# Two more weight slots for experts beyond their own capacity, and another order of places in a block of an MoE encoder layer

## The diff under test

The order of the places in a block is new. Places beyond the ranks get two more slots, 8 and 9, where the rows of the shared expert lie until they have been added (step 6); the two slots are open from step 7, up to five steps before the end. Slot 7 may hold a place up to three steps before the end instead of six. The gate diagonals used to lie over the shared rows and were made one per step, with their gates, from step 16; now they lie where slots 8 and 9 were, so that only the gates are taken there and the diagonals are made ten per step in four late steps, once those slots are done with. Not shown below: `strict` and `row_of` have other addresses, and three semaphores of the loads of the modulation rows have become one.

```diff
...
@@ -59,9 +60,8 @@
 assert most_beyond() <= N_OVER
-BLOCK = (("rank", 0), ("rank", 4), ("over", 0), ("rank", 3), ("over", 1), ("over", 2), ("rank", 1), ("rank", 7),
-         ("over", 3), ("rank", 2), ("rank", 6), ("rank", 5), ("over", 4), ("over", 5))
-N_BLOCKS = 8
+BLOCK = (("over", 3), ("over", 4), ("over", 1), ("rank", 4), ("rank", 2), ("rank", 5), ("over", 2), ("over", 5),
+         ("rank", 3), ("rank", 0), ("rank", 1), ("rank", 7), ("over", 0), ("rank", 6))
@@ -86,11 +86,12 @@
 SHARED_AT, GATES_AT = 2, 16
-RANK_SLOTS, OVER_SLOTS = (0, 1, 2, 3, 7), (4, 5, 6)
-FIRST_FREE = {1: -5, 2: -4, 3: -3, 7: -2, 0: -1, 4: -3, 5: -2, 6: -1}
-SLOT7_END = N_STEPS - 6
+RANK_SLOTS, OVER_SLOTS = (0, 1, 2, 3, 7), (4, 5, 6, 8, 9)
+ADDED_AT = SHARED_AT + 5
+FIRST_FREE = {1: -5, 2: -4, 3: -3, 7: -2, 0: -1, 4: -3, 5: -2, 6: -1, 8: ADDED_AT, 9: ADDED_AT}
+SLOT_END = {7: N_STEPS - 3, 8: N_STEPS - 5, 9: N_STEPS - 5}
@@ -99,7 +100,7 @@
     for i, (kind, _, first) in enumerate(PLACES):
         last = (first + PLACE_OF.count(i) - 1) // 4
-        among = [s for s in (RANK_SLOTS if kind == "rank" else OVER_SLOTS) if s != 7 or last < SLOT7_END]
+        among = [s for s in (RANK_SLOTS if kind == "rank" else OVER_SLOTS) if last < SLOT_END.get(s, N_STEPS)]
         s = min(among, key=lambda n: free[n])
         slot_for[i] = (s, loads[s], holds[s])
@@ -107,6 +108,10 @@
+DIAG_AT = max((PLACES[SLOT_LAST[s]][2]) // 4 for s in (8, 9)) + 1
+assert DIAG_AT + 4 <= N_STEPS
 END_ORDER = (4, 0, 1, 2, 3)
@@ -451,12 +456,14 @@
         h2_t = at("h2_t", [P, KD, NT], after("h2_rows"))
         sh_rows = at("sh_rows", [P, 5, D], L0)
-        diag = at("diag", [P, 4, TOP_K, P], L0)
+        slot8 = at("slot8", [P, WIDE], after("x_got"))
+        slot9 = at("slot9", [P, WIDE], after("slot8"))
+        diag = at("diag", [P, 4, TOP_K, P], places["slot8"][0])
         diag_s = at("diag_s", [P, TOP_K // 2, N_SAMPLE], after("diag"))
-        assert places["diag_s"][1] <= places["sh_rows"][1]
-        slot4 = at("slot4", [P, WIDE], places["h2_t"][0])
+        assert places["diag_s"][1] <= places["slot9"][1]
+        slot4 = at("slot4", [P, WIDE], after("slot9"))
         slot5 = at("slot5", [P, WIDE], after("slot4"))
         slot0 = at("slot0", [P, WIDE], after("slot5"))
...
@@ -539,9 +544,11 @@
         by_64 = at("by_64", [P, N_EXPERTS], after("ones_bf"), BF16, 2)
         minus_no = at("minus_no", [1, N_EXPERTS], after("by_64"), BF16, 2)
-        assert places["minus_no"][1] <= places["xt"][1]
+        row_of = at("row_of", [N_EXPERTS, P], after("minus_no"))
+        strict = at("strict", [P, NT], places["sg"][0], BF16, 2)
+        assert places["strict"][1] <= places["hid"][1] and places["row_of"][1] <= places["xt"][1]
         assert max(b for _, b in places.values()) <= nc.sbuf_usable_end
-        slots = [slot0, slot1, slot2, slot3, slot4, slot5, slot6, slot7]
+        slots = [slot0, slot1, slot2, slot3, slot4, slot5, slot6, slot7, slot8, slot9]
...
@@ -807,6 +813,8 @@
                 eng.wait_ge(wo_added, 10)
                 eng.wait_ge(h2_ready, 5)
+            elif n in (8, 9):
+                eng.wait_ge(shared_added, 2)
         def out_bank(i):
...
@@ -1195,7 +1203,7 @@
             pool.wait_ge(idx_w_ready, 1)
             for n in over_places:
-                if SLOT_FOR[n][2] is None:
+                if SLOT_FOR[n][2] is None and FIRST_FREE[SLOT_FOR[n][0]] < 0:
                     load_over(n)
             for i in range(1, N_STEPS + 1):
@@ -1203,7 +1211,8 @@
                         gather(n)
                 for n in over_places:
-                    if SLOT_FOR[n][2] is not None and last_step_of(SLOT_FOR[n][2]) == i - 1:
+                    s, _, last = SLOT_FOR[n]
+                    if i - 1 == (FIRST_FREE[s] if last is None else last_step_of(last)):
                         load_over(n)
                 scatter(i - 1)
...
@@ -2578,9 +2585,9 @@
                 chain(v.tensor_tensor(sh_rows[0:n, t, :], sh_rows[0:n, t, :], g2_shared[stream(t)][0:n, :], ALU.mult))
                 ins = v.tensor_tensor(x5[0:n, t, :], x5[0:n, t, :], sh_rows[0:n, t, :], ALU.add)
-                if t == 4:
+                if t in (4, 3):
                     ins.then_inc(shared_added, 1)
-                    dve.wait_ge(shared_added, 1)
+                    dve.wait_ge(shared_added, 1 if t == 4 else 2)
                 else:
                     chain(ins)
@@ -2589,7 +2596,11 @@
                 chain(v.scalar_tensor_tensor(out=rank_hit[0:n, :], in0=rank_rows[0:n, t, :], scalar=float(r),
                                              in1=gates[0:n, t, :], op0=ALU.is_equal, op1=ALU.mult, accum_out=g))
-                v.tensor_scalar(diag_of(t, r), ident[0:n, 0:n], g, None, ALU.mult).then_inc(diag_ready, 1)
+            def diag_of_rank(t, r):
+                n = tokens(t)[1]
+                v.tensor_scalar(diag_of(t, r), ident[0:n, 0:n], rank_gate[0:n, t, r:r + 1], None, ALU.mult)\
+                    .then_inc(diag_ready, 1)
             x_half(0)
@@ -2609,6 +2620,11 @@
                 if 0 <= i - GATES_AT < 5 * TOP_K:
                     gate_of_rank(*divmod(i - GATES_AT, TOP_K))
+                if i == DIAG_AT:
+                    for s in (8, 9):
+                        dve.wait_ge(d_full, 2 * (last_step_of(SLOT_LAST[s]) + 1))
+                for j in range(10 * (i - DIAG_AT), 10 * (i - DIAG_AT) + 10) if DIAG_AT <= i < DIAG_AT + 4 else ():
+                    diag_of_rank(*divmod(j, TOP_K))
             out_half(N_STEPS - 1)
```

More of the change, by code:

```diff
@@ L39 @@
 PART = 32
+N_BLOCKS = 8
 CAPACITY = (8, 4, 3, 3, 2, 2, 1, 1)
@@ L53, in most_beyond @@
         for i, n in enumerate(level):
-            over = -(-max(n - PART * CAPACITY[rank // 8], 0) // (PART * BEYOND))
+            over = -(-max(n - PART * CAPACITY[rank // N_BLOCKS], 0) // (PART * BEYOND))
             most[i] = -1000
@@ L507, in build @@
         lists = at("lists", [P, len(LIST_TILES), PART], after("value"))
-        strict = at("strict", [P, NT], after("lists"), BF16, 2)
-        ident_bf = at("ident_bf", [P, P], after("strict"), BF16, 2)
+        ident_bf = at("ident_bf", [P, P], after("lists"), BF16, 2)
         before = at("before", [N_EXPERTS, N_EXPERTS], after("ident_bf"))
         before_bf = at("before_bf", [N_EXPERTS, N_EXPERTS], after("before"), BF16, 2)
-        row_of = at("row_of", [N_EXPERTS, P], after("before_bf"))
-        row_end = at("row_end", [P, 1], after("row_of"))
+        row_end = at("row_end", [P, 1], after("before_bf"))
         key_col = at("key_col", [N_EXPERTS, 1], after("row_end"))
@@ L578, in build @@
         mod_bias, mod_out = sem("mod_bias"), [sem(f"mod_out{i}") for i in range(2)]
-        wout_in, x5_in, g1_in, sc2_in, sh2_in, g2_in, r_in = (
-            sem("wout_in"), sem("x5_in"), sem("g1_in"), sem("sc2_in"), sem("sh2_in"), sem("g2_in"), sem("r_in"))
+        wout_in, x5_in, mod_in, g2_in, r_in = sem("wout_in"), sem("x5_in"), sem("mod_in"), sem("g2_in"), sem("r_in")
         wo_full, part_ready, wo_added, inv_ready = (
@@ L599, in build @@
         shared_added = sem("shared_added")
-        slot_in = [sem(f"slot_in{i}") for i in range(8)]
+        slot_in = [sem(f"slot_in{i}") for i in range(len(slots))]
         x_got_in = [sem(f"x_got_in{i}") for i in range(4)]
@@ L911, in _ @@
             for s in range(2):
-                sp.dma_start(g1_bc[:, s, :], mod_rows_of(0, s)).then_inc(g1_in, 16)
+                sp.dma_start(g1_bc[:, s, :], mod_rows_of(0, s)).then_inc(mod_in, 16)
             for s in range(2):
-                sp.dma_start(sc2_bc[:, s, :], mod_rows_of(2, s)).then_inc(sc2_in, 16)
+                sp.dma_start(sc2_bc[:, s, :], mod_rows_of(2, s)).then_inc(mod_in, 16)
             sp.wait_ge(c_normed, 3)
@@ L920, in _ @@
             for s in range(2):
-                sp.dma_start(sh2_bc[:, s, :], mod_rows_of(1, s)).then_inc(sh2_in, 16)
+                sp.dma_start(sh2_bc[:, s, :], mod_rows_of(1, s)).then_inc(mod_in, 16)
             sp.dma_start(r_w[:, :, :], io["w_router"][0].rearrange("(k p) n -> p k n", p=P)).then_inc(r_in, 16)
@@ L1143, in _ @@
             for c in range(CAPACITY[0]):
-                made(g.memset(rank_end[:, c:c + 1], float(8 * len([n for n in CAPACITY if n > c]))))
+                made(g.memset(rank_end[:, c:c + 1], float(N_BLOCKS * len([n for n in CAPACITY if n > c]))))
             made(g.iota(more_end[:, :], pattern=[[64 * PART * BEYOND, N_MORE]], base=0, channel_multiplier=0, **iota))
@@ L2386, in _ @@
             dve.wait_ge(x5_in, 32)
-            dve.wait_ge(g1_in, 32)
-            dve.wait_ge(sc2_in, 32)
-            dve.wait_ge(sh2_in, 32)
+            dve.wait_ge(mod_in, 3 * 32)
             def stream(t):
```

## The computation

```python
def _moe(h, l, w_router, b_router, w_e_gate, w_e_up, w_e_down, w_s_gate, w_s_up, w_s_down):
    t = h.reshape(-1, shp[-1])
    s = jax.nn.sigmoid((t @ w_router[l]).astype(jnp.float32))
    _, sel = lax.top_k(s + b_router[l].astype(jnp.float32), TOP_K)
    g = jnp.take_along_axis(s, sel, axis=-1)
    g = g / jnp.sum(g, axis=-1, keepdims=True) * ROUTED_SCALE
    gates = jnp.sum(jax.nn.one_hot(sel, N_EXPERTS, dtype=jnp.float32) * g[..., None], axis=1).astype(t.dtype)
    out = (jax.nn.silu(t @ w_s_gate[l]) * (t @ w_s_up[l])) @ w_s_down[l]
    ...
        a = jnp.einsum('nd,edf->nef', t, w_e_gate[l, es])
        u = jnp.einsum('nd,edf->nef', t, w_e_up[l, es])
        hid = jax.nn.silu(a) * u * gates[:, es, None]
        out = out + jnp.einsum('nef,efd->nd', hid, w_e_down[l, es])
    ...
```

## Baseline

| | |
|---|---|
| median of 3 runs | 1178.49 us (1176.5 to 1181.91) |
| profiled execution, first to last instruction | span 1174.5 us; no other time of it is given |
| TensorE / VectorE / ScalarE / GpSimd busy | 91% / 42% / 31% / 30% |
| TensorE busy, 660 to 1060 us | 397.5 of 400 us, granted clock 1.00 |
| TensorE busy, 1060 to 1100 us | 32.2 of 40 us, granted clock 0.87 |
| granted clock, 1070 to 1078 / 1078 to 1086 / 1086 to 1094 / 1094 to 1101 us | 1.00 / 0.65 / 0.71 / 1.00 |
| share of the DMA engines, 660 to 1060 us | 0.82 to 0.92 in slices of 40 us |
| VectorE busy, 1020 to 1060 us | 10.4 of 40 us |
| shared expert's down products end | 621.7 us |
| gate and up products of step 0, of step 1, of step 71 begin | 623.6, 629.15, 1094.4 us |

### One profiled run, no edit

One profiled execution on the slowest core, in us unless ns is written; L12 is line 12 of the kernel. 1 busy time (PEld: TensorE's weight loads), 2 busy tenths in 40 slices (PEclk: granted clock), 3 DMA queues, 4 the chain that ended last, 5 costly groups with the idle time before them and its releaser, 6 DMA issues.

```text
span 1174.5 us, 24457 instructions
## 1 busy us (share of the span) xinstructions
PE 1064.8 (91%) x9716; PEld 647.3 (55%) x9716; DVE 498.6 (42%) x1249; ACT 368.1 (31%) x898; POOL 358.0 (30%) x411
## 2 busy tenths in 40 slices
PE   4899998899789977799899999999999999997596
PEld 1798896566674544445455555555555555553242
DVE  5427892154116556444632744333333332221146
ACT  5434431244235467511122222222222222221111
POOL 2233423332321124230222443444343434442000
PEclk9799998899899977799889999999999999998799
DMA  9322225664235000030174898979797979785496
GB/s 362 145 75 80 85 83 192 205 218 174 65 133 193 1 1 2 1 118 36 45 300 161 284 401 267 386 262 388 264 384 265 378 271 374 263 317 177 113 402 262
DMA packets 58417, 238.83 MB, mean 203 GB/s; under 512 B 22670, under 2 KB 22750, under 8 KB 46270
## 3 DMA queue, kind: packets, MB, share of 16 engines
q1 hardware_dynamic: 27792, 181.20, 41.6%
q0 software_dynamic: 30512, 56.06, 13.5%
HBM read 292.05 MB, written 47.40 MB: 289 GB/s over the span
## 4 chain that ended last, share of the span: by engine, by line
PE 82%; DMA 7%; DVE 3%; ACT 3%; issue 3%; POOL 2%; SPq 0%; DVEq 0%; POOLq 0%; ACTq 0%
PE bank L2063 22%; PE bank L2081 11%; PE bank L2045 5%; PE bank L1548 5%; PE bank L1550 5%; PE bank L1549 5%; PE bank L1871 4%; PE bank L2123 3%; PE bank L1654 2%; PE bank L1576 2%; DMA ada_third<-in_w_ada 2%; PE bank L1965 2%; PE bank L2069 2%; DMA w_stage<-in_w_in 1%; PE bank L1799 1%
## 5 line engine op out<-in xcount | busy, mean ns | idle before, releaser
L2063 PE MATMUL bank<-slot,xt 128*32 128x256 f32 x4608 | 264.8, 382 | 11.7 <-issue 9.9
L2063 PEld LDWEIGHTS bank<-slot,xt 128*32 128x32 f32 x4608 | 152.7, 111 | 139.8 <-issue 56.6
L1548 PE MATMUL bank<-h_hi,w_hi 128*128 128x288 f32 x464 | 142.4, 307 | 0.0
L2081 PE MATMUL bank<-slot,hid_t 128*32 128x512 f32 x1152 | 138.5, 598 | 0.7 <-ACT hid_t L1513 0.7
L1549 PE MATMUL bank<-h_lo,w_hi 128*128 128x288 f32 x464 | 139.0, 300 | 0.0
L1550 PE MATMUL bank<-h_hi,w_lo 128*128 128x288 f32 x464 | 138.8, 299 | 0.0
L1507 ACT ACTIVATE sg<-bank 128x128 f32<-128x128 f32 x72 | 20.0, 278 | 279.7 <-PE bank L2063 279.7
L2566 DVE TENSOR_TENSOR hid<-sg,bank 128x128 f32<-128x128 f32 x72 | 20.7, 288 | 187.9 <-ACT sg L1507 179.7
L777 POOL TENSOR_TENSOR w_lo<-w_stage,w_hi 128x1024 fp32r<-128x1024 f32 x28 | 67.1, 2395 | 106.8 <-ACT w_hi L1244 106.7
L1548 PEld LDWEIGHTS bank<-h_hi,w_hi 128*128 128x128 f32 x464 | 89.8, 194 | 12.1 <-issue 11.8
L1172 POOL DMA_INDIRECT x_got<-x_dram,idx_tok x72 | 73.4, 1019 | 63.9 <-DVE idx_tok L2543 36.8
(11 more groups left out here) (397 smaller groups left out, 1544.1 us busy)
## 6 DMA issues: line engine op xcount, KB each, us to landing
slot<-in_w_moe SPq DMA_DIRECT2D x65, 1536.0 KB, 11.6
w_stage<-in_w_ada SPq DMA_DIRECT2D x32, 512.0 KB, 5.3
pairs<-pair_dram SPq DMA_DIRECT2D x16, 1024.0 KB, 10.2
w_stage<-in_w_in SPq DMA_DIRECT2D x29, 512.0 KB, 3.7
resid<-in_w_ada SPq DMA_DIRECT2D x2, 2048.0 KB, 13.3
w_out_sb<-in_w_out SPq DMA_DIRECT2D x1, 4096.0 KB, 14.3
o_t<-in_x_t SPq DMA_DIRECT2D x4, 576.0 KB, 5.7
feat<-in_w_ada SPq DMA_DIRECT2D x1, 2048.0 KB, 17.9
```

The lines of the kernel that those rows point to most:

```text
L1548: mm(out, hi_w, hi_x, start=first, stop=False)
L2063: ins = mm(bank[2 + i % 2][r, 0:2 * P], xt[:, i % 2, k, r], slot_of(place_no)[:, 2 * P * k:2 * P * (k + 1)], start=(k == 0), stop=(k == KD ...
L2081: ins = mm(bank[4 + 2 * (i % 2) + c][r, :], hid_t[:, i % 2, r], slot_of(place_no)[:, 2 * D + 512 * c:2 * D + 512 * c + 512], start=True, s ...
```

## On the chip

Faster: a run takes 1.3% less time than it did.

The changed kernel takes 1162.01 us (median of four runs, 1158.53 to 1164.75) against 1177.49 us before, a ratio of 0.987 (95% interval 0.9838 to 0.9902). Over the 17 runs of the kernel before in this study its median is 1175.42 us, and by that the gain is 13.4 us; by the four runs beside the changed kernel's it is 15.5 us. The profiled executions have spans of 1174.5 and 1160.7 us.

The account below looks back on a forecast made before the run. TensorE was taken to bound the 72 expert steps, 6.44 us each, so only waits for weights could go: -7.4 - 3.0 - 2.0 + 1.5 = -10.9 us, giving 1168 us, range 1162.5 to 1176.5.

Parts of the forecast that it names:

- The stall before step 70: Expert steps, before step 70: the longest wait for weights, 7.4 us, and 3.0 us of low clock behind it come back.
- Slot 7 three steps longer: Last block: slot 7 open longer, with large ranks last, gives the last rank load about two steps, 12.9 us, of lead.
- The small waits: Other waits before gate and up products: 2 of 2.5 us back, as two more slots let loads start earlier.
- A new wait of 1.5 us in step 1: Step 1: slot 6 is free at 621.7 us, its load lands 7.9 us after issue: about 1.5 us of new wait.
- The diagonals in late steps: Four late steps: ten diagonals, 2.9 us of VectorE per step, fit beside the 1.7 us it is otherwise busy.

## Looking back

### Why the prediction was right in its cause and short in its size

The measured gain comes from waits for weights in the expert steps: from the start of the first to the start of the last step's gate and up products the time fell from 470.6 to 457.2 us, 13.4 us, while the rest of the trace became 0.8 us shorter ahead of them and 0.5 us longer behind them; the median of the runs fell by 13.4 us, from 1175.42 (17 runs) to 1162.01 us. The prediction was 1168 us in a range of 1162.5 to 1176.5 us; the time lies 0.5 us under the range.

- *The stall before step 70 (forecast: 10.4 us back).* Measured: steps 70 and 71 started 13.85 and 9.45 us behind the step before, and start 6.44 us apart now, 10.4 us less. The cause was the one forecast: one rank load whose slot came free only when its products should start. Letting slot 7 take places to the last step, with all else as before, took that wait away too and measured 1166.8 us against 1175.4.
- *Slot 7 three steps longer (forecast as part of the cure).* It does nothing here: by the slot rule the new order gives the same slots whether slot 7 ends six or three steps before the end; its last place ends at step 62 in both. What cures the end is that the new order leaves every rank load at least four steps between the last use of the slot's old place and its own first use, where one load had two. With the new order alone, slot 7 ending as before, that stall was gone.
- *The small waits (forecast: 2.0 of 2.5 us back).* Measured: 2.9 us, with the slower first matmuls behind each wait, in steps 12, 21, 30 and 39. With the old order put back and the two new slots kept they were gone, and the expert steps were 3.2 us shorter than before.
- *A new wait of 1.5 us in step 1 (forecast).* It did not come: this is the step of the prediction that failed. It gave the first load of slot 6 the 7.9 us that was the median landing of 48 loads. 41 of these move no weights, so it was no price of a weight load; the shortest took 2.1 us, so most of it was time spent waiting behind or beside other transfers. The load in question is an empty one too; it was issued at 622.01 us and its last update came 6.2 us later, at 628.20 us, 0.14 us before the products that need it began. Step 1 starts 5.56 us behind step 0 in both kernels. With 0.14 us to spare, that nothing was waited for is a near thing. The forecast's own rows, besides, give 621.7 + 7.9 - 629.15 = 0.5 us and not 1.5.
- *The base.* The forecast subtracted 10.9 us from 1178.49 us, the median of three runs; 17 runs put it at 1175.42. Of the 5.6 us between 1167.6 and 1162.0 us, 3.1 are this base, 1.5 the wait that did not come, and 0.9 what the small waits gave back beyond the forecast. None of the three alone would have put the time under the range.
- *The diagonals in late steps (forecast: no cost).* Right: TensorE is busy for 13.00 of 13 us in those steps.

What the prediction did not see is what the two slots are for. It named them a help of 2 us. With the new order alone, without the two slots, the kernel takes 1246.0 us, 5.9% more than before: seven steps wait 68.7 us in all for empty places whose slot comes free two steps earlier. With the two slots alone, in the old order, it takes 1169.9 us, and the stall at the end stays. So neither part of the change gives the whole gain by itself: the order removes the stall at the end and makes new ones, and the slots remove those, which is 84 us with the low clock behind them. With the old order, both slots and slot 7 open to the end the time is 1162.5 us, the same as the change's, so the order is one way to give the last loads their time, and not the only one. A rival, that the new order gains by spreading the transfers more evenly, is ruled out: with that order alone the kernel is slower, and without it as fast.

Why an empty load is late can be read in the traces, though no run tested it by itself. In the kernel before, ahead of step 21, take the last update of each semaphore. A gather of rows issued by GpSimd at 743.13 us landed at 760.32 us. Two empty weight loads, issued at 747.49 and 748.78 us, had their last updates at 760.50 and 760.70 us, a scatter issued at 750.08 us at 760.89 us. They land in the order of issue, about 0.2 us apart; the step began at 760.59 us. The only load with weights in GpSimd's queue there had landed before, at 747.89 us, so what held them was not its bytes. While the first of the seven waits of the new order alone lasted, 217 packets of SyncE's weight loads took 96.9% of the DMA engines' time in 6 us, and GpSimd's queue got 203 packets through in 5.3% of it; when nothing else was under way, the 144 small packets of an empty load landed 2.1 us after issue. The reading that fits is that an empty load's packets wait behind what GpSimd issued before, and this queue takes turns with SyncE's weight loads; a run without these loads would show it. The Trainium skill, "DMA: Bandwidth & Descriptors", section "SWDGE vs HWDGE vs iDMA", states that one queue alone is allocated for the DMAs that GpSimd issues; the trace agrees with its order of 760.32, 760.50, 760.70 and 760.89 us. The same page of the Trainium skill, section "Anatomy of one DMA — SWDGE (gpsimd) path", gives about 2.0 us as the fixed cost of such a DMA; the shortest landing here, 2.1 us, agrees, but the empty loads that were waited for took 7 to 13 us, so the fixed cost is a lower bound and not a price.

### What to carry to other kernels

For a buffer that is loaded anew, count the steps between the last use of its old content and the first use of the new one, for every load and above all in the last block: in this kernel the smallest of these numbers, not the number of buffers, said where TensorE stalled. A reordering and the buffers that it needs must be priced together, since the order alone cost 5.9% here and both together gained 1.3%. Before a median from the trace is used as a price, ask what it is the median of.

### What the runs showed of the hardware that was not expected

A transfer that moves no weights is not free where something waits for it: an indirect load with every row skipped still sent 144 packets of 4 bytes. It landed 2.1 us after its issue when nothing else was under way, and 10.3 us after it when the DMA engines were busy (share 1.00, 385 GB/s).
